# Forward transform of a long convolution over four token residues, with the products of a spectrum in the step of its second group of four

**Trace summary.** One profiled execution on the slowest core, in us unless ns is written; L12 is line 12 of the kernel. 1 busy time (PEld: TensorE's weight loads), 2 busy tenths in 40 slices (PEclk: granted clock), 3 DMA queues, 4 the chain that ended last, 5 costly groups with the idle time before them and its releaser, 6 DMA issues. The chain is left out here.

```text
span 2185.6 us, 28295 instructions
## 1 busy us (share of the span) xinstructions
PE 2090.8 (96%) x11084; PEld 1609.7 (74%) x11084; DVE 1370.6 (63%) x2351; ACT 816.1 (37%) x1185; POOL 795.0 (36%) x478
## 2 busy tenths in 40 slices
PE   7949999999999999999999999999999999999998
PEld 6847788888878877888888866555877536777786
DVE  8563399995556478488883033257775584377752
ACT  3414333333233377333332242345663422322222
POOL 6614455664545511344444421122001432312232
PEclk9979999999999999999999999999999979999999
DMA  5032344443434521244443322121002213222221
GB/s 188 2 44 87 102 139 140 141 135 116 128 118 131 125 45 25 87 139 143 143 134 97 90 112 70 39 58 41 2 20 78 77 77 125 80 94 77 106 69 67
DMA packets 57891, 201.84 MB, mean 92 GB/s; under 512 B 10521, under 2 KB 11721, under 8 KB 54207
## 3 DMA queue, kind: packets, MB, share of 16 engines
q1 hardware_dynamic: 40464, 156.92, 22.7%
q0 software_dynamic: 13568, 41.94, 6.3%
q10 hardware_dynamic: 3728, 1.18, 0.3%
HBM read 179.04 MB, written 10.49 MB: 87 GB/s over the span
## 5 line engine op out<-in xcount | busy, mean ns | idle before, releaser
L1668 POOL TENSOR_TENSOR w_lo<-raw,w_hi 128x1024 fp32r<-128x1024 f32 (+1 forms) x224 | 561.8, 2508 | 823.7 <-ACT w_hi L1224 823.4
L1224 ACT ACTIVATE w_hi<-raw 128x1024 fp32r<-128x1024 f32 (+1 forms) x224 | 233.8, 1045 | 836.1 <-PE psum L678 643.6
L671 PE MATMUL psum<-h_hi,w_hi 128*128 128x512 f32 x800 | 319.1, 399 | 1.6 <-ACT h_hi L1318 1.2
L672 PE MATMUL psum<-h_hi,w_lo 128*128 128x512 f32 x800 | 311.7, 390 | 0.0
L678 PE MATMUL psum<-h_lo,w_hi 128*128 128x512 f32 x800 | 198.0, 389 | 0.0
L671 PE MATMUL psum<-f_lo,w_hi 128*128 128x512 f32 x480 | 189.6, 395 | 2.3 <-POOL w_lo L1668 2.2
L672 PE MATMUL psum<-f_lo,w_lo 128*128 128x512 f32 x480 | 187.3, 390 | 0.0
L671 PEld LDWEIGHTS psum<-h_hi,w_hi 128*128 128x128 f32 x800 | 150.3, 188 | 38.5 <-ACT h_hi L1318 3.3
L672 PEld LDWEIGHTS psum<-h_hi,w_lo 128*128 128x128 f32 x800 | 150.3, 188 | 32.1 <-issue 2.2
L678 PEld LDWEIGHTS psum<-h_lo,w_hi 128*128 128x128 f32 x800 | 150.0, 188 | 31.3 <-issue 0.2
L1214 ACT ACTIVATE big<-psum 128x384 f32<-128x384 f32 (+6 forms) x182 | 89.9, 533 | 163.4 <-PE psum L974 47.6
(11 more groups left out here) (433 smaller groups left out, 4157.9 us busy)
## 6 DMA issues: line engine op xcount, KB each, us to landing
raw<-in_ffn_w_up SPq DMA_DIRECT2D x88, 512.0 KB, 3.6
raw<-in_ffn_w_down SPq DMA_DIRECT2D x32, 512.0 KB, 3.6
raw<-in_hy_in SPq DMA_DIRECT2D x32, 512.0 KB, 5.7
ffn_buf<-in_ada_w POOLq DMA_DIRECT2D x28, 512.0 KB, 5.0
sq<-in_ada_w POOLq DMA_DIRECT2D x20, 512.0 KB, 5.1
raw<-in_ssm_w_glu SPq DMA_DIRECT2D x16, 512.0 KB, 3.6
spec<-big SPq DMA_DIRECT2D x8, 1024.0 KB, 4.1
big<-spec SPq DMA_DIRECT2D x8, 1024.0 KB, 4.8
```

What stands on the lines that cost most here:

```text
L671: pe.matmul(o, hi[:, k, :], h_of(k), start=k == 0, stop=False)
L672: pe.matmul(o, lo[:, k, :], h_of(k), start=False, stop=False)
L1224: act.activation(w_parts(n)[0], raw[:, (n % 4) * HALF:(n % 4) * HALF + w], ACT.Copy).then_inc(S["w_hi"], 1)
L1668: pool.tensor_tensor(lo, raw[:, (n % 4) * HALF:(n % 4) * HALF + w], hi.bitcast(F32), ALU.subtract) \
```

**Old kernel.**

- median of 3 runs: 2192.05 us (2191.8 to 2194.19)
- profiled execution, its own time: 2187.39 us
- its span, first to last instruction: 2185.6 us
- PE busy: 2090.8 us, 96% of the span
- DVE busy: 1370.6 us, 63%
- ACT busy / POOL busy: 816.1 us, 37% / 795.0 us, 36%
- mean granted TensorE clock: 0.983 of 2.4 GHz

**Task.**

```python
def long_conv(u, k_f, skip):
    y = irfft(rfft(u, n=2 * L) * k_f, n=2 * L)[:L]
    return y + u * skip

def hyena_mixer(h, w_in, ...):
    p = h @ w_in                       # 1024 -> 4096: three parts and a gate
    u = short_conv(p[..., :3072])      # three taps
    z = parts[0]
    for o in range(2):
        z = parts[o + 1] * long_conv(z, k_f[:, o], skip[o])
    return (z * silu(gate)) @ w_out
```

**Patch.** The tokens are now split by their residue modulo 4. For each of the 128 lower frequencies a pass makes eight sums (cosine and sine, four residues), each of one matmul of 128x512, with a table of its own (QUARTERS, 512 KB, loaded by POOL over the old table once the filters' last forward transform is done). They come in two groups of four (`z_quarters`, part 0 and 1), after two different tiles (QUARTER_AT). ACT copies two of each four (`z_odd`), and DVE combines each four with four operations of 128x512 (`z_first`) into YW, which holds the results until a second fold (`z_fold`, one operation of 128x1024 and two of 128x512 for each spectrum) gives the two spectra. Products and sums follow at once in the same step: the first spectrum's in the step of the second group of four, the second's in the next step (PRODUCT_AT). In a step DVE now does the short convolution, the inverse's part, `z_first`, then fold, products and sums. The tables of steps are new; the turns read every fourth token in place of every second. The hunk that names the new semaphore is left out.

```diff
@@ -389,6 +389,7 @@
         ZT = sq[:, :].rearrange("p (s n) -> p s n", s=4)
 
         YW = bigv(12288, 4096).rearrange("p (f a n) -> p f a n", f=2, a=4)
+        QUARTERS = bigv(16384, 1024).rearrange("p (a r n) -> p a r n", a=2, r=4)
         DFT = bigv(16384, 4096)
         FWDC = DFT[:, 0:1024].rearrange("p (s k) -> p s k", s=4)
         FWDS = DFT[:, 1024:2048].rearrange("p (s k) -> p s k", s=4)
@@ -399,10 +400,12 @@
         PD = bigv(26624, 2048)
         OCS = bigv(28672, 1024).rearrange("p (a n) -> p a n", a=2)
         SILU_G = (rms[:, 0:L], sq[:, 0:L])
-        TURN_AT = {8: (0, 0), 11: (0, 1), 15: (1, 0), 19: (1, 1)}
-        SPECTRUM_AT = {9: 0, 10: 1, 12: 2, 14: 3, 16: 4, 18: 5, 20: 6, 22: 7}
-        BACK_AT = {13: (0, 0), 17: (0, 1), 21: (1, 0), 26: (1, 1)}
-        SPEC_LOAD_AT = {t + 4: u + 1 for t, u in SPECTRUM_AT.items() if u < 7} | {9: 0}
+        TURN_AT = {5: (0, 0), 9: (0, 1), 15: (1, 0), 20: (1, 1)}
+        QUARTER_AT = {6: (0, 0), 7: (0, 1), 12: (1, 0), 13: (1, 1), 18: (2, 0), 19: (2, 1), 23: (3, 0), 24: (3, 1)}
+        PRODUCT_AT = {7: 0, 8: 1, 13: 2, 14: 3, 19: 4, 20: 5, 24: 6, 25: 7}
+        BACK_AT = {11: (0, 0), 17: (0, 1), 22: (1, 0), 27: (1, 1)}
+        QUARTER_OF = (((0, 0), (0, 2), (1, 1), (1, 3)), ((0, 1), (0, 3), (1, 0), (1, 2)))
+        SPEC_LOAD_AT = {t + 4: u + 1 for t, u in PRODUCT_AT.items() if u < 7} | {6: 0}
 
         FR = bigv(0, 8192).rearrange("p (d s n) -> p d s n", d=2, s=4)
         DEC = bigv(8192, 4096).rearrange("p (s n) -> p s n", s=4)
@@ -1077,21 +1080,18 @@
                         k = 4 * hf + c
                         if t == 0:
                             pe.wait_ge(*((S["z_ready"], k + 1) if o_ else free(("z0", k))))
-                        p0 = t // 2 + 256 * (t % 2)
-                        i = pe.transpose(o[:, c * P:(c + 1) * P], Z0[:, k, p0:p0 + 255:2], mat("ident"))
+                        i = pe.transpose(o[:, c * P:(c + 1) * P], Z0[:, k, t:t + 509:4], mat("ident"))
                     fills(i, key)
 
-            def z_spectrum(o_, hf, f):
-                u = 4 * o_ + 2 * hf + f
-                for a, (tab, par) in enumerate(((FWDC, 0), (FWDC, 1), (FWDS, 0), (FWDS, 1))):
-                    key = ("sp", u, a)
+            def z_quarters(p_, part):
+
+                if p_ == 0 and part == 0:
+                    pe.wait_ge(S["quarters_in"], 16)
+                for i_, (a, r) in enumerate(QUARTER_OF[part]):
+                    key = ("sp", p_, part, i_)
                     o = take(pe, key)
-                    for t in range(2):
-                        if f == 0 and a in (0, 1):
-                            pe.wait_ge(*free(("zt", o_, hf, 2 * par + t)))
-                        i = pe.matmul(o, tab[:, 2 * par + t, f * P:(f + 1) * P],
-                                      ZT[:, 2 * par + t, :], start=t == 0, stop=t == 1)
-                    fills(i, key)
+                    pe.wait_ge(*free(("zt", p_ // 2, p_ % 2, r)))
+                    fills(pe.matmul(o, QUARTERS[:, a, r, :], ZT[:, r, :], start=True, stop=True), key)
 
             def z_back(o_, hf):
                 keys = [("y", o_, 4 * hf + c) for c in range(4)]
@@ -1120,9 +1120,8 @@
                                   [(S["spec_read"], u)] if u else [(S["spec_out"], 128)]])
                 if t in TURN_AT:
                     z_turn(*TURN_AT[t])
-                if t in SPECTRUM_AT:
-                    u = SPECTRUM_AT[t]
-                    z_spectrum(u // 4, (u // 2) % 2, u % 2)
+                if t in QUARTER_AT:
+                    z_quarters(*QUARTER_AT[t])
                 if t in BACK_AT:
                     z_back(*BACK_AT[t])
 
@@ -1559,17 +1558,18 @@
             spectrum_odd(3, 1)
             def z_turn(o_, hf):
                 if 2 * o_ + hf:
-                    act.wait_ge(*full(("sp", 4 * o_ + 2 * hf - 1, 3)))
+                    act.wait_ge(*full(("sp", 2 * o_ + hf - 1, 1, 3)))
                 for t in range(4):
                     evac(("zt", o_, hf, t), ZT[:, t, :])
 
-            def z_odd(u):
-                if u:
-                    act.wait_ge(S["cs_ready"], 2 * u)
-                    act.wait_ge(*free(("sp", u - 1, 0)))
-                    act.wait_ge(*free(("sp", u - 1, 2)))
+            def z_odd(p_, part):
+
+                n = 2 * p_ + part - 1
+                if n >= 0:
+                    act.wait_ge(*free(("sp", n // 2, n % 2, 0)))
+                    act.wait_ge(*free(("sp", n // 2, n % 2, 2)))
                 for a, i in ((1, 0), (3, 1)):
-                    evac(("sp", u, a), OCS[:, i, :])
+                    evac(("sp", p_, part, a), OCS[:, i, :])
 
             def z_skip(o_, hf):
 
@@ -1594,14 +1594,14 @@
                     if t >= 2:
                         act.wait_ge(S["gate2"], t - 1)
                     if t == 1:
-                        act.wait_ge(*full(("sp", 7, 3)))
+                        act.wait_ge(*full(("sp", 3, 1, 3)))
                     if t:
                         z_hi(t - 1)
                     evac(("zg", t), SILU_G[t % 2], func=ACT.Silu)
                 if n in TURN_AT:
                     z_turn(*TURN_AT[n])
-                if n in SPECTRUM_AT:
-                    z_odd(SPECTRUM_AT[n])
+                if n in QUARTER_AT:
+                    z_odd(*QUARTER_AT[n])
                 if n - 1 in TURN_AT:
                     z_skip(*TURN_AT[n - 1])
             z_hi(7)
@@ -1792,6 +1792,9 @@
                     i.then_inc(S["abs_used"], 1)
                 pool.wait_ge(S["abs_used"], 8 * u + 8)
                 pool.sem_inc(S["abs_sum"], 1)
+            pool.wait_ge(*full(("fs", 3, 1, 3)))
+            pool.dma_start(QUARTERS, A["quarters"].rearrange("p (a r n) -> p a r n", a=2, r=4)) \
+                .then_inc(S["quarters_in"], 16)
             for n in range(HALVES_AT["hy"] + 2, HALVES_AT["end"]):
                 split_lo(n)
 
@@ -2435,29 +2438,41 @@
                     if f == 0 and u < 3:
                         norm_split("nw1", lambda k: adac(1, 1, k), lambda k: adac(1, 0, k), NW1_ROWS[u], rms_nw1)
 
-            def z_fold(u):
-
-                ks = [("sp", u, a) for a in range(4)]
-                own()
+            def z_first(p_, part):
+
+                ks = [("sp", p_, part, a) for a in range(4)]
+                own()
+                if p_ and not part:
+                    dve.wait_ge(*full(("y", (p_ - 1) // 2, 4 * ((p_ - 1) % 2) + 3)))
                 for a in range(4):
                     dve.wait_ge(*full(ks[a]))
                 dve.wait_ge(*free(ks[1]))
                 dve.wait_ge(*free(ks[3]))
-                cs, oc, os_ = CS.rearrange("p a (s n) -> p a s n", s=2), OCS[:, 0, :], OCS[:, 1, :]
-                for i, (k, ops) in enumerate(((ks[0], ((oc, ALU.add), (oc, ALU.subtract))),
-                                              (ks[2], ((os_, ALU.add), (os_, None))))):
-                    TT(cs[:, i, 0, :], ps(k), ops[0][0], ALU.add).then_inc(S["cs_ready"], 1)
-                    x, y = (ps(k), ops[1][0]) if ops[1][1] else (ops[1][0], ps(k))
-                    frees(TT(cs[:, i, 1, :], x, y, ALU.subtract), k)
+                c, s_, oc, os_ = ps(ks[0]), ps(ks[2]), OCS[:, 0, :], OCS[:, 1, :]
+                step(TT(YW[:, 0, part, :], c, oc, ALU.add))
+                frees(TT(YW[:, 1, 3 * part, :], c, oc, ALU.subtract), ks[0])
+                step(TT(YW[:, 0, 3 - part, :], s_, os_, ALU.add))
+                x, y = (os_, s_) if part else (s_, os_)
+                frees(TT(YW[:, 1, 1 + part, :], x, y, ALU.subtract), ks[2])
+
+            def z_fold(u):
+
+                if u % 2 == 0:
+                    own()
+                    for part in range(2):
+                        for a in (0, 2):
+                            dve.wait_ge(*free(("sp", u // 2, part, a)))
+                half_, cs = YW[:, u % 2], CS.rearrange("p a (s n) -> p a s n", s=2)
+                step(TT(cs[:, :, 0, :], half_[:, 0::2, :], half_[:, 1::2, :], ALU.add))
+                step(TT(cs[:, 0, 1, :], half_[:, 0, :], half_[:, 1, :], ALU.subtract))
+                step(TT(cs[:, 1, 1, :], half_[:, 3, :], half_[:, 2, :], ALU.subtract))
+                own()
 
             def z_products(u):
 
                 C, Sn = CS[:, 0, :], CS[:, 1, :]
                 Kr, Qi = SPEC[:, 0:1024], SPEC[:, 1024:2048]
                 pr, pq = PD[:, 0:1024], PD[:, 1024:2048]
-                dve.wait_ge(S["cs_ready"], 2 * (u + 1))
-                dve.wait_ge(*free(("sp", u, 0)))
-                dve.wait_ge(*free(("sp", u, 2)))
                 dve.wait_ge(S["spec_in"], 16 * (u + 1))
                 step(TT(pr, C, Kr, ALU.mult))
                 step(TT(pq, Sn, Qi, ALU.mult))
@@ -2478,9 +2493,6 @@
                 dve.wait_ge(S["spec_read"], u + 1)
                 step(TT(C, C, Sn, ALU.add))
                 imag = steps[0]
-                if u >= 2 and f == 0:
-                    v = u // 2 - 1
-                    dve.wait_ge(*full(("y", v // 2, 4 * (v % 2) + 3)))
```

(19 more changed lines are left out.)

**Effect.** Run time went up by 1.0%.

The kernel after takes 2213.6 us (median of 4 runs, 2211.64 to 2216.1) against 2191.93 (4 runs, 2189.78 to 2194.19): ratio 1.0101, 95% interval 1.0081 to 1.012, so 21.7 us slower. The forecast was 2222, in a range from 2196 to 2246.

A forecast was written before the change was run, and what follows sets the result against it. PE was taken as the bound, busy 259.9 of the stage's 260.7 us. Saving -28.3, stalls +45.8, clock +11.6, turn +1.1 make +30.2: 2187.4 becomes 2217.6, forecast as median 2222, range 2196 to 2246.

The forecast's parts named there:

- The saving on PE: Forward transform: 8 matmuls a pass instead of 16 save 27.5 us, plus one 0.78 us stall gone; together 28.3 us.
- The walk through the passes: PE, DVE and POOL followed through four passes: PE stalls at the inverses 11.7, 11.7, 10.5 and 11.9 us.
- stalls: PE's waits at the inverses for banks and DVE's sums: 45.8 us in all, 26 of them from twelve POOL subtractions.
- the turn: Transposes reading every fourth element load weights slower: 0 to 2.2 us for 16, taken as 1.1.
- The clock: PE's granted clock falls after each pass's stall of 8 us or more: 2.9 us each, 11.6 in all, bounds 0 to 26.8.
- the row taken: Earlier trace at 137.49 us, after 26.55 us idle: PE at half speed for 5.8 us, 2.9 us lost.
- third collision: A POOL subtraction meeting a DVE run of fold, products and sums; each was counted as 2.17 us, twelve in all.
- POOL does not give way: Answers the rival that DVE keeps its place against POOL: 2183 at full clock (chance 0.08), 2195 with clock loss (0.05).
- DVE is a limit: Answers the rival that DVE is no limit and banks are free in time: 2164 us, chance 0.04.
- rival 3: SP's queue brings weights late behind spectrum loads; two passes lose some 3 us more each: 2228 us, chance 0.05.

The follow-up runs named there:

- light_run: Kernel after with products and sums of every spectrum cut to a sixteenth of their columns: 2163.57 us, ratio 0.9872.
- keep_pe: Kernel after with 22 dummy matmuls of 128x256 ahead of the inverse in the first two passes: 2209.08 us, ratio 1.0079.
- small_sub: Kernel after with POOL's subtractions for the weights of tiles 8 to 31 cut from 1024 columns to 16: 2191.51 us, ratio 0.9993.
- paired_mid: Kernel after with both groups of four directly behind the previous inverse, spectra loads later, short convolutions between products and sums of both runs: 2181.95 us, ratio 0.9951.
- paired_small: paired_mid with POOL's subtractions of tiles 8 to 31 cut to 16 columns: 2162.07 us, ratio 0.9858.
- spec_later: Kernel after with the spectra's loads one or two tiles further back in SP's order: 2215.87 us, ratio 1.0111.

**Why the prediction was right.**

- *The saving on PE*, 28.3 us: light_run shows 28.5.
- *The walk through the passes.* The pieces of the stage at their pitches add up to 231.8 us with the new groups of 3.43, so 50.5 us were lost in the 282.3. The prediction had 58.5: 45.8 of stalls, 11.6 of clock, 1.1 for the turn. PE's waits in the trace are 38.6 us, and they stand where the walk put them: 10.4 and 10.4 in the first two passes (forecast 11.7 each), 1.5 and 7.25 in the third (1.7 and 8.8), 3.4 and 5.7 in the fourth (3.8 and 8.1). The first pass's second part starts 35.8 us behind the groups, forecast 37.1.
- *The clock.* The parts of the inverse behind the waits take 14.88 and 14.75 us (56 records each, 12.08 at full clock), 8.65, 8.83 and 8.98 (32 each, 6.90): 11.2 us lost. For the whole stage, PE is busy for 243.69 us in after and for 232.17 in light_run with as many records, 11.5 us less. That this meets the forecast's 11.6 is in part luck: the clock came back sooner than after the row taken, with 1.7 to 2.8 us lost at each fall against 2.9, but it fell five times, not four. The fifth fall is in the fourth pass's wait of 3.4 us (granted clock 0.50 from 2110 to 2112). keep_pe shows 2.5 us at one of the falls.
- *What was sized too high.* The stalls, by 7.2 us. In each of the first three passes the third collision begins during a short convolution and costs 1.1 us, not 2.17 (records of L2466 of 2.23, 2.25 and 2.27 us). In the fourth, the slow records of the first part fill 1.9 us of what was forecast as the second wait, so that time stands under the clock instead. The forecast of 2222 was 8 us too high by these and by the turn. The upper end of its range, 2246, is more than the two terms named for it give (2222 + 6 + 15.2 = 2243).
- *The turn* costs nothing more: 1.92 us for its 16 transposes, and the weight loads of every fourth element are those of every second (210 ns against the 209 of the earlier trace rows):

```profile
L1083 PEld LDWEIGHTS psum<-mats,big x64: 198/210/213, 1870.7 to 2034.7; 128*128 128x128 f32 x64
```

The rule of the Trainium skill (SBUF — State Buffer, Door 1: The DMA port swizzle) that each access that crosses to a new line of 16 bytes pays would have made this step dearer; the measurement differs, so for these loads the rule does not hold between a step of two and one of four floats.
- *The rivals.* POOL does not give way (small_sub); DVE is a limit (light_run), and by its order and its collisions more than by its amount of work (paired_mid, paired_small); SP's queue was late as rival 3 said, with a wait of ACT of 12.6 us at its longest, yet PE waited for DVE at that time, and bringing the weights in time gained nothing (spec_later).

**What to carry to other kernels.**

Work taken from the bound engine is worth only what the engine that feeds it can follow in its order: 28 us less on PE became 22 us more because two 12 us runs, lengthened by POOL, stood in front of short convolutions of 1.4 us that release banks and in front of the sums that the inverse needs, and because the clock fell in the waits. Moving those small releasing operations into the middle of the runs, and giving the runs a longer stretch of PE's work to lie beside, turned the same operations into a gain of 0.5%. Count the bank ring by hand, eight takes back, for every take behind a long run, and count a POOL operation that meets a DVE operation with both inputs in SBUF as DVE time: here up to 2.2 us for an operation that takes POOL 2.4 us.

**What was not expected of the hardware.**

Weights that come late did no harm, and in the traces they helped a little: in after, two of ACT's late roundings kept POOL out of DVE's runs, and with the queue repaired the stage was 2.7 us longer in its one trace (spec_later). The collisions are worth some two thirds of what the schedule is: 21.4 us of stage from after to small_sub and 19.3 from paired_mid to paired_small, against 30.9 from after to paired_mid. With POOL's operations cut short the kernel after is level with before (0.9993), and paired_mid's order goes from 2182 to 2162.
